# Spreading the weighted sums of the modulation rows: one per level of the triangular inverses, the rest behind the attention steps

### What is the reference?

```python
sh1, sc1, g1, sh2, sc2, g2 = jnp.split(jax.nn.silu(c) @ w_ada[l] + b_ada[l], 6, axis=-1)
h = modulate(rms(x), sh1, sc1).astype(x.dtype)
proj = h @ w_in[l]
...
ya = dsa_attention(...)          # 8 heads: scores, top 256 keys, softmax, values
yb = gated_deltanet(...)         # chunks: T = inverse(eye + Lmat), then a recurrence over chunks
mix = jnp.concatenate([ya, yb], axis=-1).astype(x.dtype) @ w_out[l]
x = x + (g1[:, None, :] * mix).astype(x.dtype)
h = modulate(rms(x), sh2, sc2).astype(x.dtype)
y = peer(h, w_query[l], sub_keys[l], u_tab[l], v_tab[l])
x = x + (g2[:, None, :] * y).astype(x.dtype)
```

### What does the change do?

The first eight terms stay two to a level, in levels 3 to 6 of the first pair. From the second pair on, each of the 21 levels has one term in place of two. The 19 terms left follow in `TAIL`, up to two on DVE behind each "s" step (scores of a head) and each "t" step (transposed weights of a head): they end behind the scores of the sixth head.

```diff
+        N_TERMS = KC * N_ROWS
         ROWS_FROM, ROWS_STEP = 3, 2
+        TAIL_TERMS = 2
+
+        def terms_at(p, l):
+            n = LEVELS * p + l - ROWS_FROM
+            if n < 0:
+                return range(0)
+            fast = LEVELS - ROWS_FROM
+            return range(ROWS_STEP * n, ROWS_STEP * (n + 1)) if n < fast else range(fast + n, fast + n + 1)
+        TAIL_FROM = terms_at(PAIRS - 1, LEVELS - 1)[-1] + 1
...
                 if l < LEVELS:
-                    at = ROWS_STEP * (LEVELS * p + l - ROWS_FROM)
-                    for i in range(max(at, 0), min(at + ROWS_STEP, KC * N_ROWS)):
+                    for i in terms_at(p, l):
                         row_weigh_dve(dve, step, i // KC, i % KC)
...
             rec = delta_dve(dve, step)
+            term = TAIL_FROM
             for kind, n, *piece in TAIL:
                 if kind == "rec":
                     rec(n, *piece)
                 elif kind != "rows":
                     attention_dve(dve, step, kind, n)
+                if kind in ("s", "t"):
+                    for term in range(term, min(term + TAIL_TERMS, N_TERMS)):
+                        row_weigh_dve(dve, step, term // KC, term % KC)
+                        term += 1
```

### What does the profiler show before the change?

The page is one execution under the profiler, slowest core; times in us unless marked ns, Lnnn a source line. Parts: engine busy times, 40 slices in busy tenths (PEclk is TensorE's granted clock), DMA queues, the critical chain, the costliest instruction groups (busy, mean ns, idle before and its releaser), DMA issues.

```text
span 937.8 us, 9330 instructions; the slowest of 8 cores (929.3 to 937.8 us)
## 1 busy us (share of the span) xinstructions
PE 739.6 (79%) x3152; PEld 463.7 (49%) x3152; DVE 564.8 (60%) x1176; ACT 264.1 (28%) x613; POOL 330.1 (35%) x375
## 2 busy tenths in 40 slices
PE   0589889999989999799999778567666667576765
PEld 0566734545478999797757733222222222232222
DVE  1743839977366988974417395554647474744442
ACT  4512324335424444214423212121212111121110
POOL 6027447640153765620000433333232334144310
PEclk9869999999968999969999978989797988799898
DMA  8953770130040343225046999999999999999992
GB/s 250 308 114 113 187 239 22 29 129 1 21 158 1 91 123 100 84 74 148 14 135 185 313 338 332 339 333 335 334 336 335 335 334 335 334 337 328 338 339 75
DMA packets 52720, 194.06 MB, mean 207 GB/s; under 512 B 8897, under 2 KB 11201, under 8 KB 36161
## 3 DMA queue, kind: packets, MB, share of 16 engines
q0 software_dynamic: 19584, 138.42, 44.2%
q1 hardware_dynamic: 33090, 55.05, 19.8%
HBM read 192.93 MB, written 0.52 MB: 206 GB/s over the span
## 4 chain that ended last, share of the span: by engine, by line
PE 47%; DMA 29%; DVE 15%; issue 4%; ACT 3%; SPq 1%; another core or an unknown queue 0%; POOL 0%; POOLq 0%; DVEq 0%; ACTq 0%
DMA arena<-uv_tab,idx 25%; PE pair L1837 14%; PE pair L1603 9%; PE pair L1134 4%; PE pair L1155 4%; PE pair L1559 3%; DMA arena<-w_ada 3%; PE pair L1449 1%; DVE arena L1701 1%; DVE rows L604 1%; DMA arena<-w_in 1%; DVE arena L743 1%; DVE top L742 1%; PE pair L1402 1%; SPq L1909 1%
## 5 line engine op out<-in xcount | busy, mean ns | idle before, releaser
L1603 PE MATMUL pair<-arena,diag 128*128 128x512 f32 x512 | 269.4, 681 | 127.2 <-ACT diag L1630 127.2
L1543 POOL DMA_INDIRECT arena<-uv_tab,idx x128 | 137.7, 1076 | 344.3 <-PE pair L1603 223.8
L1701 DVE CUSTOM_DVE_ANT_0 arena<-arena 128x1024 f32<-128x1024 f32 x128 | 155.3, 1223 | 163.6 <-DMA arena<-uv_tab,idx 163.5
L1603 PEld LDWEIGHTS pair<-arena,diag 128*128 128x128 f32 x512 | 107.3, 217 | 288.6 <-ACT diag L1630 170.2
L1837 PE MATMUL pair<-arena 128*128 128x512 f32 (+3 forms) x560 | 177.4, 477 | 7.5 <-DMA arena<-w_in 6.2
L1837 PEld LDWEIGHTS pair<-arena 128*128 128x128 f32 x560 | 90.8, 193 | 87.3 <-issue 78.4
L1072 POOL TENSOR_TENSOR arena<-arena,level 128x512 f32<-128x512 f32 x56 | 79.5, 1441 | 122.8 <-PE pair L1134 56.4
L1639 ACT ACTIVATE gel<-dots 128x2 f32<-128x2 f32 x64 | 13.0, 203 | 313.5 <-DVE dots L1701 313.5
L621 POOL TENSOR_SCALAR arena<-arena,c_sb 128x128 f32<-128x128 f32 x64 | 45.6, 712 | 50.0 <-DMA arena<-w_ada 44.5
L1134 PE MATMUL pair<-arena 128*128 128x64 f32 x384 | 53.1, 294 | 9.4 <-DVE arena L902 5.0
L1134 PEld LDWEIGHTS pair<-arena 128*128 128x128 f32 x384 | 51.3, 212 | 11.6 <-DVE arena L906 5.0
(11 more groups left out here) (266 smaller groups left out, 877.0 us busy)
## 6 DMA issues: line engine op xcount, KB each, us to landing
arena<-w_ada SPq DMA_DIRECT2D x10, 2048.0 KB, 10.5
arena<-w_in SPq DMA_DIRECT2D x6, 2048.0 KB, 10.0
arena<-w_query SPq DMA_DIRECT2D x4, 2048.0 KB, 10.5
arena<-x SPq DMA_DIRECT2D x2, 2048.0 KB, 14.0
arena<-w_ada POOLq DMA_DIRECT2D x8, 512.0 KB, 5.0
arena<-w_out SPq DMA_DIRECT2D x2, 2048.0 KB, 9.8
arena<-uv_tab,idx POOLq DMA_INDIRECT x128, 23.4
arena<-w_in SPq DMA_DIRECT2D x1, 1024.0 KB, 11.2
```

The costliest lines, as they stand in the source:

```text
L1543: pool.indirect_dma_start(out=ring[j % RING], out_offset=None, in_=uv_tab[:, :], in_offset=bass.IndirectOffsetOnAxis(ap=idx[:, j:j + 1], a ...
L1603: ins = pe.matmul(bank(hf), diag[j % 4][:, :], uv[:, D + hf * HALF:D + (hf + 1) * HALF], start=(j == 0), stop=(j == NJ - 1))
L1701: dve.tensor_tensor_reduce(out=junk[j % 2], in0=uv[:, 0:D], in1=h2, scale=1.0, scalar=0.0, op0=ALU.mult, op1=ALU.add, accum_out=dots[:, j: ...
```

### How fast was the old version?

| | before |
|---|---|
| median of 3 runs | 940.61 us (937.96 to 989.47) |
| the profiled execution | 939.95 us, span of the slowest core 937.8 us |
| PE busy | 739.6 us (79%) |
| DVE busy | 564.8 us (60%) |
| ACT busy | 264.1 us (28%) |
| POOL busy | 330.1 us (35%) |
| row terms, L604 | 48, from 282.6 to 418.3 us of the span |
| chain that ended last | PE 47%, DMA 29%, DVE 15%, issue 4%, ACT 3% |

### What did the forecast say?

TensorE was taken to bound both places most of the time, with DVE on the chain where pairs begin. Inverses gain 3 to 4 us, attention loses 5: about 1.5 us lost before the clock; forecast 941 us, 934 to 948.

### Did it help?

The kernel now needs 0.63% less time.

| | before | after |
|---|---|---|
| median of 5 runs | 941.63 us | 934.89 us (932.91 to 935.89) |
| ratio, with its 95% interval | | 0.9937 (0.9916 to 0.9959) |
| profiled execution, span of its slowest core | 939.95 us, 937.8 us | 935.75 us, 934.0 us |
| inverses (first matmul of level 1 to first attention scores) | 162.6 us | 153.0 us |
| attention (first scores to first matmul with w_out) | 46.0 us | 51.2 us |

The ratio is 5.9 us of 941.6 us, with an interval of 3.9 to 7.9 us. The ratios compare executions in the usual, fast state; one execution of the kernel before, at 989.47 us with a lower granted clock on some cores, is left out of this one. The stage times are medians over the eight cores of the profiled executions. The two stages that the change touches give 9.6 us and take 5.2 us. The experts, behind both, are 2.3 us shorter.

A forecast was written before the change was run, and what follows sets the result against it.

The forecast's parts named there:

- the gain booked for the inverses: Inverses: with 19 or 20 row terms taken out, 3 to 4 us gained, before any effect of the clock.
- Terms that stand on the chain: Heads of the later pairs: about five removed terms on the chain, 0.8 to 1.65 us each, some 5 us.
- The first count: Inverses: some 5 us for about five row terms on the chain, before allowing for GpSimd's masks.
- the discount: Inverses: removing terms partly only uncovers GpSimd's masks beside them, so some 5 us became 3 to 4 us.
- The clock: Last pair's head: a shorter stall may keep TensorE's clock, up to 8.5 us, at about one in four; outside the sum.
- The attention: 19 terms come back there: 3 to 4 us over four heads, 1.7 us ahead of them; 5 us booked as lost.
- The later loads of w_out: Weights of w_out: come later, second half starting near 466 us, but still there at its use; no loss booked.
- The other side: Strongest way to a faster kernel: the clock holds and the attention hides more than booked, for 932 us.

### Why was the prediction wrong?

The prediction was that the kernel would stay about as it was, at 941 us; its sum had it 1.5 us slower, which from the 940.6 us before is 942 us, and it gives no reason for the difference. It became 0.9937 of the time, 934.9 us: inside the range of 934 to 948 us, but on the side of faster, where slower was expected. The step that failed is the gain booked for the inverses, 3 to 4 us, with nothing for the clock of TensorE in it; they gave 9.6 us.

**The main cause.** The inverses of the triangular matrices became 9.6 us shorter (162.6 to 153.0 us, medians of the cores) and the attention 5.2 us longer (46.0 to 51.2 us). The difference, 4.4 us, lies in the interval of the measured gain, 3.9 to 7.9 us. The gain comes from VectorE's queue at the joints of the pairs of chunks, the last level of one pair and the first levels of the next. There two terms stood ahead of a subtraction for which TensorE waits; at the joint of the second and the third pair its wait of 1.34 us is gone with one term. By estimate about half of the gain are such waits and about half is TensorE's clock, which fell behind them. With the number of terms as after the change, but two in each of the levels at the joints again and next to none between, the inverses took 163.3 us. With all terms where they were before the change but at half the width, they took 154.5 us. The number of terms counts as well: with all 40 terms of the later pairs kept in the inverses but moved aside from the joints, up to three to a level, they took 160.0 us, and a run with 28 there, two to a level and none at the joints, took 156.0 us. In both of these runs the second and third pair had full clock (but for one core), and the last pair lost at its own clock, 0.81 on nearly all cores, what the others won.

**Terms that stand on the chain: named rightly, sized too small.** The prediction counted some 5 us of row terms on the chain and booked 3 to 4 us, since GpSimd's masks run beside them. Measured, about 4.9 us of waits and work at full clock went, if the rest is put to the clock by length times (1 - granted clock). The first count was right; the discount was not. Where VectorE's terms stand beside GpSimd's masks, the one that starts later is slowed: a mask that began 0.16 us behind a term took 1.71 us beside the term's 0.75 us, and a term that began 0.01 us behind a mask took 1.81 us beside the mask's 1.27 us. The discount took the mask for the limit behind the terms; the subtraction that TensorE waits for stood behind the terms alone. The Trainium skill, page "SBUF — State Buffer", section "Who interferes with whom", says that a VectorE instruction with two inputs in SBUF contends with a GpSimd instruction that reads SBUF; the durations of these two cases agree.

**The clock: the step that failed.** The prediction looked at the clock of the last pair alone, gave its recovery one chance in four and left it out of the sum. But the second pair ran below full clock as well, at 0.92 on five cores and 0.96 on three. The five had 6.8 us at the lower of the two levels, 1.2 GHz, at the first joint of two pairs, 2 to 3 us behind waits of TensorE of 0.70 and 0.92 us. The three had 3.4 us at the second joint, beginning at a wait of 1.34 us. After the change 0.69 and 0.11 us of waits are left at the first joint and 0.53 and 0.15 us at the second, and the second and third pair have a clock of 1.00 on all eight cores. Over the four pairs about 5.0 us less are lost to the clock by this estimate: 2.7 us in the second, 1.9 us in the fourth, 0.3 us in the first and 0.1 us in the third. For the fourth it is rather 1.1 us, since the cores with an equal time at half clock before and after, 6.8 us, are already 1.7 us apart (41.3 and 39.5 us) of the 2.8 us in the mean. With terms put back at the joints every core had a dip in the second or third pair again; with the joints free or the terms halved none had. The Trainium skill, page "TensorE: Matmul & The Clock Gate", section "What's actually happening", says that how busy the engine has been sets its clock to full or half. The trace agrees on the two levels: before the change 16 matmuls of one line took 3.41 us at the head of the last pair, in the dip, and 1.79 us at full clock.

**The attention: right in its total, in part by luck.** The prediction booked 5 us as lost: 3 to 4 us over four heads, with 5.6 us a head for VectorE where TensorE had needed 4.8, and 1.7 us ahead of them. Measured were 5.2 us in all, but only 2.2 us in the four heads, where a head took 4.66 to 5.75 us. Ahead of them TensorE's wait grew by 1.3 us, and its clock fell to half for 3.4 us on all eight cores. The prediction had named that as a risk and booked nothing for it. In the run with 28 terms in the later pairs and 12 in the attention the same waits came without the dip on seven cores of eight, and the stretch from the second to the third head took 9.6 us in place of 11.2 us, so the dip is worth some 1.6 us. A head count too high and a clock term left out cancelled. With the terms there cut to 8 columns the attention took 46.5 us, without the dip: VectorE has slack there, but not the 3.3 us a head that four terms need.

**The later loads of w_out: right.** They were forecast to arrive in time. From the first matmul with w_out to the first with w_query it took 24.2 us before and after.

**The other side.** The strongest way to a faster kernel was named as the clock holding and the attention hiding more than booked, for 932 us. The first happened in part. The heads did hide more than booked, but the dip ahead of them took it back.

**What stays open.** The dip at the head of the last pair. TensorE waits there 3.56 us before the change and 3.01 us after it, and half clock lasts 17 us or 7 to 10 us. Before the change it was long on four cores and short on four; after it, short on all, but in the run with the attention's terms at 8 columns, the same kernel up to there, it was 20.5 us on one core, and with the terms at half width 17 and 20 us on two. So its being short on all eight is in part luck. With the joints free it was long on all eight cores, and with the terms moved aside on seven, although the wait was shorter there (2.10 and 1.99 us). So 1 to 2 us of the 9.6 us hang on something that no run here isolates, and the best placement for the last pair wasn't found.

### What carries over to other kernels?

Background work on an engine with slack is free only where nobody waits for that engine next: list the instruction behind it, and who waits for that one. Count a wait of TensorE at its length and then look, stretch by stretch, whether the granted clock drops behind it; here, by estimate, the clock lost about as much again as the waits, 5.0 us beside 4.9 us. A mean load says neither: with seven terms a pair the inverses took 153.0 or 163.3 us depending on where they stood. Moving all of them aside isn't enough either, as a level hides only so many: 160.0 us with up to three to a level.

### What did the runs show of the hardware?

- TensorE's granted clock fell to half 2 to 3 us behind a pair of waits as short as 0.70 and 0.92 us, or at a single one of 1.34 us, at its end, and came back 3.4 or 6.8 us later. Each of the 16 cores of the two kernels with two full-width terms a level at the joints had it at one joint at least. The same waits left the clock full at other joints: of the eight cores before the change three kept it at the first joint and five at the second.
- In the attention waits of 2.04 and 0.69 us were followed by 3.4 us at half clock on eight cores of eight after the change, and on one of eight in the run with 12 terms there in place of 19.
- The wait of 3.57 us at the head of the last pair was followed by 7 us or by 17 us at half clock, on different cores of one and the same program, and waits of 2.10 and 1.99 us by 17 us on 15 of 16 cores.
- A VectorE term of 128x512 with two inputs in SBUF took 0.75 us when it started ahead of GpSimd's mask and up to 1.81 us when it started behind it; a mask took 1.27 or 1.71 us in the two cases. Four VectorE instructions of 128x128 at the head of the last pair, beside the masks, took 3.7 us before and 4.7 us after.
